# Two splits of the y half, and the first two w_out tiles around the last mask, in an eight-core hybrid attention and state-space layer

**Trace summary.** The page is one execution under the profiler, slowest core; times in us unless marked ns, Lnnn a source line. Parts: engine busy times, 40 slices in busy tenths (PEclk is TensorE's granted clock), DMA queues, the critical chain, the costliest instruction groups (busy, mean ns, idle before and its releaser), DMA issues.

```text
span 831.9 us, 11978 instructions; the slowest of 8 cores (824.0 to 831.9 us)
## 1 busy us (share of the span) xinstructions
PE 792.1 (95%) x4767; PEld 680.8 (82%) x4767; DVE 405.4 (49%) x673; ACT 357.7 (43%) x704; POOL 192.7 (23%) x139
## 2 busy tenths in 40 slices
PE   2789999999999999999999999998999999999897
PEld 2567787888888888888898888988888898989785
DVE  4586586556656656565342332415234241413554
ACT  5656453356356355464442433424243242513442
POOL 3583022203213123123322113231211222121001
PEclk9999999999999999999999999999999999999999
DMA  8421020101101101102352311111111111116901
GB/s 232 152 84 45 1 76 26 52 1 51 52 0 52 51 1 51 26 26 54 127 36 74 100 41 51 52 51 28 49 42 36 52 52 51 29 48 187 292 3 50
DMA packets 68750, 51.69 MB, mean 62 GB/s; under 512 B 4252, under 2 KB 63320, under 8 KB 68440
## 3 DMA queue, kind: packets, MB, share of 16 engines
q1 hardware_dynamic: 68520, 49.88, 21.1%
q0 software_dynamic: 176, 1.05, 1.2%
HBM read 48.83 MB, written 2.10 MB: 61 GB/s over the span
## 4 chain that ended last, share of the span: by engine, by line
PE 88%; DVE 5%; SPq 2%; issue 2%; ACT 1%; POOL 1%; DMA 1%; DVEq 0%; POOLq 0%; ACTq 0%
PE ps L1617 20%; PE ps L1619 20%; PE ps L1618 20%; PE ps L1801 3%; PE ps L1655 3%; PE ps L1638 2%; PE ps L1819 2%; DVE conv_out L897 2%; PE ps L1775 2%; PE ps L1844 2%; PE ps L1845 2%; PE ps L1846 2%; PE ps L1729 1%; PE ps L1772 1%; SPq L679 1%
## 5 line engine op out<-in xcount | busy, mean ns | idle before, releaser
L1617 PE MATMUL ps<-u_hi,w_hi 128*128 128x512 f32 (+3 forms) x928 | 339.7, 366 | 1.1 <-POOL w_lo L772 1.1
L1619 PE MATMUL ps<-u_hi,w_lo 128*128 128x512 f32 (+3 forms) x928 | 330.2, 356 | 0.0
L1618 PE MATMUL ps<-u_lo,w_hi 128*128 128x512 f32 (+3 forms) x928 | 329.2, 355 | 0.0
L772 POOL TENSOR_TENSOR w_lo<-w_raw,w_hi 128x1024 fp32r<-128x1024 f32 x50 | 123.0, 2459 | 518.7 <-ACT w_hi L1252 518.7
L1619 PEld LDWEIGHTS ps<-u_hi,w_lo 128*128 128x128 f32 x928 | 175.8, 189 | 23.7
L1617 PEld LDWEIGHTS ps<-u_hi,w_hi 128*128 128x128 f32 x928 | 176.6, 190 | 22.3 <-issue 1.3
L1618 PEld LDWEIGHTS ps<-u_lo,w_hi 128*128 128x128 f32 x928 | 176.5, 190 | 20.7
L897 DVE SCALAR_TENSOR_TENSOR conv_out<-conv_in,taps,conv_out 128x512 f32<-128x512 f32 (+1 forms) x132 | 119.9, 909 | 15.6 <-ACT conv_out L1293 12.3
L1305 ACT ACTIVATE tanh<-conv_out 128x512 f32<-128x512 f32 (+1 forms) x44 | 26.4, 599 | 95.4 <-DVE conv_out L897 95.4
L1109 DVE CUSTOM_DVE_ANT_0 probs<-ps,front_masks 128x512 f32<-128x512 f32 x32 | 22.1, 690 | 80.4 <-PE ps L1775 80.4
L1150 DVE TENSOR_TENSOR keys_lo<-ps,keys_hi 128x320 fp32r<-128x320 f32 (+2 forms) x32 | 15.8, 516 | 85.7 <-ACT keys_hi L1425 85.7
(11 more groups left out here) (206 smaller groups left out, 1015.3 us busy)
## 6 DMA issues: line engine op xcount, KB each, us to landing
w_raw<-in_w_in SPq DMA_DIRECT2D x52, 512.0 KB, 3.8
late<-in_w_out SPq DMA_DIRECT2D x16, 512.0 KB, 9.3
x_tok<-in_x SPq DMA_DIRECT2D x14, 512.0 KB, 8.1
x_tok_last<-in_x SPq DMA_DIRECT2D x2, 512.0 KB, 7.4
front_masks<-in_masks SPq DMA_DIRECT2D x1, 1024.0 KB, 4.7
y_d<-y POOLq DMA_DIRECT2D x1, 1024.0 KB, 14.9
late<-y_d SPq DMA_DIRECT2D x1, 1024.0 KB, 8.0
x_res<-in_x SPq DMA_DIRECT2D x1, 1024.0 KB, 12.9
```

Source lines behind the costliest of these rows:

```text
L772: pool.tensor_tensor(w_lo[t % LOW_RING][:, :, :], w_raw[t % LOW_RING][:, :, :], w_hi[t % HIGH_RING][:, :, :].bitcast(F32), ALU.subtract).t ...
L1617: pe.matmul(dst, hi[:, kk, :], u_of[kk], start=(kk == 0), stop=False)
L1618: pe.matmul(dst, hi[:, kk, :], u_of[KT + kk], start=False, stop=False)
L1619: last = pe.matmul(dst, lo[:, kk, :], u_of[kk], start=False, stop=(kk == KT - 1))
```

**Starting point.**

| what | value |
|---|---|
| time, median of 3 runs (range) | 832.46 us (832.2 to 834.0) |
| the profiled execution's own time | 833.66 us |
| its span, core 6, the slowest | 831.9 us |
| spans of cores 0 to 7 | 824.8, 828.2, 827.3, 824.0, 828.5, 826.9, 831.9, 829.0 us |
| mean granted clock of cores 0 to 7 | 1.000, 0.996, 0.996, 0.998, 0.995, 0.996, 0.993, 0.994 |
| PE busy, weight loads beside it | 792.1 us (95%), 680.8 us |
| VectorE, ScalarE, GpSimd busy | 405.4, 357.7, 192.7 us |
| share of PE in the chain that ended last | 88% |

**Task.**

```python
def hybrid_layer(hid, norm_pre_w, w_in, ..., norm_post_w):
    u = rms_norm(hid, norm_pre_w)
    q, k, v, g_attn, z, xbc, dt_raw = split(einsum('bsd,de->bse', u, w_in))
    attn = mixture_of_dilations(q, k, v) * silu(g_attn)      # 16 heads of 64
    xbc = silu(causal_depthwise_conv(xbc, conv_w, conv_b))
    ...
    y = ssd_chunked(xs, dt, a, b_mat, c_mat) + d_skip * xs
    y = gated_group_rms_norm(y, z, ssm_norm_w)               # 2 groups
    mix = concatenate([attn, y])                             # 2048 wide
    out = einsum('bse,ed->bsd', mix, w_out)
    return hid + rms_norm(out, norm_post_w)
```

**Modification.** The y split of a pair moves from the middle of the classes to the place between the second and the third key bank, on ScalarE and on VectorE. The first two w_out tiles are split further apart: on ScalarE the first before the last two copies of v tokens and the second before the last exponential; on VectorE the first before the last mask and the second right behind it. PE multiplies both tiles with the first 128 tokens before it transposes the last class, and with the last 128 tokens behind that; only the latter wait for the last mask.

```diff
@@ the plan of PE's steps, behind the last pair
-        step("project", 0)
+        step("project", 0, [0])
+        step("project", 1, [0])
         turn_p(PAIRS - 1, 3)
-        step("project", 1)
+        step("project", 0, [1])
+        step("project", 1, [1])
         step("weigh", PAIRS - 1)
@@ VectorE
                         for tb in range(1, KB_):
                             low_k(j, tb)
+                            if tb == 1 and j in Y_PAIR:
+                                low_y(Y_PAIR.index(j))
...
                     for a in range(CLASSES):
                         masking(j, a)
+                        if a == CLASSES - 1 and j == PAIRS - 1:
+                            low_out(1)
                         if a:
                             take_front(j, a - 1)
                         scaling(j, a)
                         if a == 0 and j:
                             low_attn(j - 1)
-                        if a == 1 and j in Y_PAIR:
-                            low_y(Y_PAIR.index(j))
-                        if a >= 2 and j == PAIRS - 1:
-                            low_out(a - 2)
+                        if a == 2 and j == PAIRS - 1:
+                            low_out(0)
@@ ScalarE
                         if j and tb == 0:
                             keep_back_p(j - 1, 3)
+                        if tb == 1 and j in Y_PAIR:
+                            high_y(Y_PAIR.index(j))
...
-                    if j in Y_PAIR:
-                        high_y(Y_PAIR.index(j))
                     keep_v(j, 1)
                     keep_back_p(j, 1)
                     exponentiate(j, 2)
+                    if j == PAIRS - 1:
+                        high_out(0)
                     keep_v(j, 2)
                     keep_v(j, 3)
                     if j == PAIRS - 1:
-                        high_out(0)
+                        high_out(1)
                     exponentiate(j, 3)
-                    if j == PAIRS - 1:
-                        high_out(1)
                     keep_back_p(j, 2)
@@ PE, project(n, chunks, halves)
-                        pe.wait_ge(masked, UNITS)
                         pe.wait_ge(y_lo_made, GROUPS)
+                        if chunks[0] == 1:
+                            pe.wait_ge(masked, UNITS)
...
-                    if n < KO - LATE_TILES:
+                    if n < KO - LATE_TILES and LT - 1 in chunks:
                         last.then_inc(out_tiles, 1)
...
-                        project(what[1])
+                        project(*what[1:])
```

**Estimate beforehand.** PE was taken to bound the kernel, hardly resting in the pairs. Gains of 4.4 (y split), 2.0 (gap) and 1.7 us (clock dip) sum to 8.1 us, or 824.4, set to 824.9 us for cores without the dip; range 823.0 to 827.3.

**Outcome.** The kernel now needs 1.0% less time.

| what | before | after |
|---|---|---|
| time, median of 6 runs of each | 832.33 us (830.5 to 834.0) | 823.82 us (822.2 to 825.1, and one of 864.0) |
| ratio to before | 1 | 0.9897, 95% interval 0.9879 to 0.9916 |
| the profiled execution: its time, its slowest core's span | 833.66, 831.9 us | 822.23, 820.5 us |
| PE busy in it | 792.1 us (95%) | 788.1 us (96%) |
| waits of PE in pairs 3 and 4 (list of waits) | 4.4 us | none |

What follows compares the result with a forecast made beforehand.

Steps and rivals of the forecast that it cites:

- The y split costs 4.4 us in pairs 3 and 4: Pairs 3 and 4: PE loses 2.4 us on the mask and 2.0 us on the v copy; all 4.4 us gained.
- slack between the key banks: Between the key banks: both engines have slack, as third key bank, attention product, q and v's first bank precede the next score.
- The gap of 2.17 us ahead of the first w_out product closes but for 0.2 us: At the end: PE's 2.17 us idle time until 776.51 goes, 0.2 us allowed for tile 1's low part; gain 2.0 us.
- Why it closes: First w_out products: they need only tile 0's low part, placed at about 773.3, instead of the mask ending at about 776.3.
- The dip of the granted clock behind the gap costs 1.7 us and goes with it: Behind the w_out gap: PE ran 3.70 us at granted clock 0.54; without the gap 1.7 us more is gained on the slowest core.
- The sum of 8.1 us, cut to 7.5 for cores that have no dip: Whole kernel: gains of 8.1 us give 824.4; a core without the dip gains only 6.4, so 824.9 us was forecast.
- The way to slower: Pairs 3 and 4 and last scaling: moved low part stalls first scores, second w_out split delays scaling; near 834 us, slower 0.03.

**Why the prediction was right, and where its account was off.**

The forecast was 824.9 us, 7.6 us below the kernel before; measured were 823.82 us against 832.33, a ratio of 0.9897 and 8.5 us. **The main cause: ScalarE made two high parts too late. VectorE, which works in order, held the masks behind the low parts that wait for them, and ScalarE's own copy of v tokens stood behind the high part of y.** With only ScalarE's two early moves made (the high part of y between the key banks, the high part of the first w_out tile ahead of two copies of v tokens), and VectorE and PE ordered as before, the kernel took 0.9890 of the time before (0.9858 to 0.9922), and from pair 3 to the end its cores took 0.3 us more than with the whole change (medians 257.7 and 257.4 us, before 264.4 to 266.1).

- *The y split costs 4.4 us in pairs 3 and 4 and has slack between the key banks.* Right, and slightly small: the pairs with a y split took 50.05 us and the others 47.63, so 4.84 us went; the waits that the profile lists (2.4 us for the masks and 2.0 us for the copies of v tokens) leave out another 0.2 us a pair. The move alone gave a ratio of 0.9945 (0.9930 to 0.9960), and the third key bank's low part still waited 1.15 us for its high part behind the moved split.
- *The gap of 2.17 us ahead of the first w_out product closes but for 0.2 us.* Right, and slightly small (2.0 us were counted): from the last pair's copy of the middle values to the first product it took 15.31 us before and 12.90 after, 2.41 us less. The 0.2 us allowed for the second tile's low part was hardly needed: that tile's first product started 0.06 us late (768.09 us, where the pace of the products would put it at 768.03).
- *Why it closes.* Here the account was half wrong. The reason given was that PE starts on the first tile's low part alone, freed from the mask. The early low part was right: it was placed 12.1 us behind the last pair's copy of the middle values, and it ended 11.9 us behind. The freedom from the mask hardly mattered. With PE's order of before, the full wait for the mask put back and the rest kept, the gap was only 0.3 us and the ratio 0.9922 (0.9907 to 0.9937). The mask itself now ends early, because the first tile's high part now starts right behind ScalarE's third exponential, where it had started 1.8 us behind it, after two copies of v tokens. With PE's new order alone and the splits ordered as before, PE waited 0.84 and 3.08 us, and the spans were 823.0 to 827.0 us instead of 817.1 to 820.5.
- *The dip of the granted clock behind the gap costs 1.7 us and goes with it.* The mechanism held: in the three kernels with such a gap (2.17 us before and with the y move alone, 0.84 and 3.08 us with PE's order alone), 5, 4 and 4 of eight cores fell behind it; in the five with 0 to 0.3 us none of 40 did. The granted clock of 0.54 was read as one between the two levels of 1.2 and 2.4 GHz, but it is a mean over the stretch: inside it the clock was at 0.50, the lower level. The size was off: from the first product to the end a core with the dip took 55.3 to 55.4 us before and one without 53.7 to 54.0, and the slowest core came from 55.4 to 53.9, so 1.46 us. Why it is less than the 1.7 us worked out from the clock isn't shown. The Trainium skill, TensorE: Matmul & The Clock Gate, "What's actually happening", says that the clock is a gate which activity of the array opens and which is closed by default. By that rule a PE kept busy keeps its full clock, and the runs agree at this place: none of those 40 cores fell there.
- *The sum of 8.1 us, cut to 7.5 for cores that have no dip.* The three measured terms give 4.84 + 2.41 + 1.46 = 8.7 us, beside the 8.5 us between the medians. Five cores of eight had the dip in the profiled execution, the slowest among them, so the cut of half a microsecond seems not to have been called for; how often the slowest core has it in other executions isn't shown. Two terms were taken small, by 0.85 us together, and one large, by 0.24 us; that they partly cancelled is luck.
- *The way to slower, the 2.54 us low part that holds back keys, gating and q, and the second w_out split that delays the last scaling,* did not come about: no wait of PE in the pairs or ahead of the last transposes is left, and the low part of y shrank to 1.23 us by the move.

**What to carry to other kernels.**

Where an engine runs in order, ask which producer is late before you reorder the consumer: two moves of a high part on ScalarE, an engine that was 43% busy, gave all but 0.3 us of what a reordering of three engines gave. To price a stall in a repeated stage, compare the periods of one instruction from stage to stage; the list of waits came out 0.2 us short of it in each pair. And an idle gap of two microseconds on TensorE is worth more than its length where the granted clock falls behind it, here 1.46 us more.

**What the runs showed of the hardware.**

The low part of y, the same operation on the same shape, took 2.54 us before and 1.22 to 1.23 us when moved. Before, it overlapped a subtraction of GpSimd, also on 128x1024 elements. GpSimd's row, core 6 of the kernel before:

```profile
572.84 2.36 POOL L772 TENSOR_TENSOR w_lo<-w_raw,w_hi 128x1024 fp32r<-128x1024 f32 x1 [12.99 <-ACT w_hi L1252]
```

GpSimd's row ends at 575.20 us, and the low part, begun at 573.74, ended at 576.28, 1.08 us later: about as if it had stood still until GpSimd was done and then run its 1.22 us. The Trainium skill, SBUF — State Buffer, "SBUF: two separate sides", states this as a rule: VectorE and GpSimd share a pair of ports under an exclusive lock that the first keeps for its whole instruction, and an operation of VectorE with two SBUF inputs takes part in it against a GpSimd operation that reads SBUF. The trace agrees within 0.15 us. In the kernels where GpSimd was idle meanwhile (its subtraction started at 545.65 us, 2.1 us behind the low part's end, in the kernel after) the low part took 1.22 to 1.23 us each time. So about 1.3 us of each stall, as much as PE's 1.2 us wait for the mask, can be put down to this meeting: the late high part came right behind ScalarE's high part of a weight tile, and GpSimd's row waited for that one. That share is worked out from the rows; no run took the meeting away and left the late high part in place.

A gap of 2.17 us doesn't always bring the dip: 9 of 16 cores in the two kernels that had just that gap. A shorter one can: in the state-space stage, which the change doesn't touch, PE waits 1.73 us, until 122 to 127 us, and in the kernels before and after 5 of 16 cores fell to 0.50 within 2 us behind it. The two waits of a pair with a y split, 0.99 and 1.20 us and 2.3 us apart, brought none on the 16 cores of the two kernels that have them. What sets apart the cores that dip isn't shown.
